# Routing tables built per token tile, the first weight remainders behind the first gather, and a tail that sums expert rows on TensorE

**Trace summary.** The page is one execution under the profiler, slowest core; times in us unless marked ns, Lnnn a source line. Parts: engine busy times, 40 slices in busy tenths (PEclk is TensorE's granted clock), DMA queues, the critical chain, the costliest instruction groups (busy, mean ns, idle before and its releaser), DMA issues.

```text
span 1648.3 us, 22559 instructions
## 1 busy us (share of the span) xinstructions
PE 1524.2 (92%) x6943; PEld 1211.3 (73%) x6944; DVE 1404.3 (85%) x1145; ACT 1029.4 (62%) x833; POOL 202.6 (12%) x137
## 2 busy tenths in 40 slices
PE   1899999468999999999999999999999999999992
PEld 1555577457888888888888888888888888888871
DVE  4498766648999899999999999999999999999987
ACT  1113744236777777777777777777777777777761
POOL 1001542101010000000010000000100000001014
PEclk9998979579999999999999999999999999999996
DMA  9924330755888884778888888889888883888864
GB/s 336 418 109 132 149 106 39 282 222 217 364 362 361 364 360 202 310 323 347 357 360 354 362 359 360 334 336 373 363 361 371 367 368 152 323 364 355 331 248 192
DMA packets 80050, 494.21 MB, mean 300 GB/s; under 512 B 13714, under 2 KB 14454, under 8 KB 26172
## 3 DMA queue, kind: packets, MB, share of 16 engines
q1 hardware_dynamic: 48908, 331.15, 49.1%
q10 hardware_dynamic: 19008, 138.42, 20.9%
q0 software_dynamic: 12112, 24.37, 4.2%
HBM read 489.15 MB, written 25.44 MB: 312 GB/s over the span
## 4 chain that ended last, share of the span: by engine, by line
PE 83%; DVE 9%; DMA 5%; issue 1%; ACT 1%; SPq 1%; DVEq 0%; ACTq 0%; POOLq 0%
PE ps L1531 30%; PE ps L1560 23%; PE ps L1534 15%; DMA w_slots<-in_w_mod 3%; DVE arena L857 2%; PE ps L1507 2%; PE ps L1514 2%; PE ps L1525 2%; PE ps L1284 2%; DMA arena<-h_scratch,cur_tok 2%; PE ps L1406 2%; PE ps L1497 2%; PE ps L1287 1%; PE ps L1550 1%; DVE arena L816 1%
## 5 line engine op out<-in xcount | busy, mean ns | idle before, releaser
L713 ACT ACTIVATE w_ring<-w_slots 128x2048 fp32r<-128x2048 f32 x272 | 521.6, 1919 | 259.1 <-PE ps L1534 168.6
L1095 DVE TENSOR_TENSOR w_ring<-w_slots,w_ring 128x2048 fp32r<-128x2048 f32 x272 | 616.5, 2287 | 75.3 <-ACT w_ring L713 71.1
L1531 PE MATMUL ps<-w_ring,xT 128*128 128x512 f32 x2176 | 554.2, 397 | 0.0
L1531 PEld LDWEIGHTS ps<-w_ring,xT 128*128 128x128 f32 x2176 | 405.0, 189 | 85.2 <-issue 0.3
L1560 PE MATMUL ps<-w_ring,aT 128*128 128x512 f32 x1632 | 383.5, 394 | 0.0
L1560 PEld LDWEIGHTS ps<-w_ring,aT 128*128 128x128 f32 x1632 | 307.0, 188 | 67.2 <-DVE w_ring L1101 0.4
L1101 DVE TENSOR_TENSOR w_ring<-w_slots,w_ring 128x2048 fp32r<-128x2048 f32 x136 | 308.2, 2287 | 25.5 <-ACT w_ring L717 25.5
L717 ACT ACTIVATE w_ring<-w_slots 128x2048 fp32r<-128x2048 f32 x136 | 261.1, 1922 | 62.8 <-PE ps L1534 53.7
L1534 PE MATMUL ps<-w_ring,xT 128*128 128x512 f32 x1088 | 292.0, 390 | 0.0
L1534 PEld LDWEIGHTS ps<-w_ring,xT 128*128 128x128 f32 x1088 | 204.2, 188 | 44.2 <-DVE w_ring L1095 0.5
L477 POOL DMA_INDIRECT ys_scratch<-arena,cur_out x33 | 63.5, 1925 | 901.8 <-ACT arena L708 901.8
(11 more groups left out here) (254 smaller groups left out, 1231.3 us busy)
## 6 DMA issues: line engine op xcount, KB each, us to landing
w_slots<-in_exp_w SPq DMA_DIRECT2D x260, 1024.0 KB, 10.0
w_slots<-in_exp_w ACTq DMA_DIRECT2D x132, 1024.0 KB, 7.1
w_slots<-in_w_mod SPq DMA_DIRECT2D x16, 1024.0 KB, 18.6
w_slots<-in_w_in SPq DMA_DIRECT2D x8, 1024.0 KB, 20.9
w_slots<-in_w_mod SPq DMA_DIRECT2D x16, 512.0 KB, 5.2
w_slots<-ys_scratch SPq DMA_DIRECT2D x4, 2048.0 KB, 11.5
w_slots<-in_w_out SPq DMA_DIRECT2D x4, 1024.0 KB, 4.8
arena<-in_x SPq DMA_DIRECT2D x1, 2048.0 KB, 14.6
```

The costliest lines, as they stand in the source:

```text
L713: nc.scalar.activation(w_ring[:, (k + off) % NRING, HI, :], w1_slots[:, k, :], ACT.Copy).then_inc(h_w1, 1)
L1095: V.tensor_tensor(w_ring[:, r, LO, :], w1_slots[:, k, :], w_ring[:, r, HI, :].bitcast(F32), ALU.subtract).then_inc(d_w1, 1)
L1531: T.matmul(ps[:, n, :], xT[:, x, k, :], w_ring[:, r, HI, 512 * n:512 * n + 512], start=False, stop=False)
```

**Starting point.**

| | before |
|---|---|
| median of three runs | 1650.4 us |
| the profiled execution: time / span | 1650.13 us / 1648.3 us |
| TensorE (PE) busy | 1524.2 us (92%) |
| VectorE (DVE) busy | 1404.3 us (85%) |
| ScalarE (ACT) busy | 1029.4 us (62%) |
| GpSimd (POOL) busy | 202.6 us (12%) |
| chain that ended last | PE 83%, DVE 9%, DMA 5% |
| data moved | 494.21 MB, mean 300 GB/s |

**Computes.**

```python
def moe_ffn(h, router_w, router_b, w1, b1, w2, b2):
    ...
    logits = (hf @ router_w + router_b).astype(jnp.float32)
    top_vals, top_idx = lax.top_k(logits, TOP_K)
    gates = jax.nn.softmax(top_vals, axis=-1)
    ...
    order = jnp.argsort(e_flat)
    ...
    sizes = jnp.bincount(e_flat, length=N_EXPERTS)
    padded = ((sizes + EXPERT_BLOCK - 1) // EXPERT_BLOCK) * EXPERT_BLOCK
    pad_end = jnp.cumsum(padded)
    ...
    block_expert = jnp.minimum(
        jnp.searchsorted(pad_end, jnp.arange(n_blk) * EXPERT_BLOCK, side='right'), N_EXPERTS - 1)
    ...
    ys = lax.map(expert_block, (xs, block_expert)).reshape(P, D)
    y_assign = ys[dest] * g_sorted[:, None].astype(ys.dtype)
    out = jax.ops.segment_sum(y_assign, tok_sorted, num_segments=N)
    return out.reshape(B, S, D).astype(h.dtype)

# in reference():
        x = x + gate2[:, None, :] * moe_ffn(h, router_w[l], router_b[l],
                                            exp_w1[l], exp_b1[l], exp_w2[l], exp_b2[l])
    return _rmsnorm(x, final_norm_g)
```

**Change tried.** Routing: the chain from logits to one-hot, memberships and table entries runs per token tile (route); tile 0 is routed inside the projection loop ahead of the last tile's residual, tiles 1 and 2 ahead of the last router product. Router products alternate between two PSUM banks. Counts and ranks are ordered so that on TensorE all that concerns tiles 0 to 2 stands ahead of tile 3; the block counts come from one comparison and one sum. The experts of the first 8 blocks are computed ahead of v_tables; those of the next 20 behind the first one-hot, those of the last 20 later still. Slot positions and gates are computed behind v_tables. The first gather raises a semaphore (g_first) when GpSimd has issued it; VectorE waits for it ahead of its last block experts and first low parts. The third low part stands behind low_x. In the tail, TensorE adds two of each token's four rows into PSUM with identity products, ScalarE evacuates the last block's result, VectorE does one pair sum and three passes for each tile, and GpSimd does nothing.

```diff
-            def gather(g):
+            def gather(g, first=False):
                 pool.wait_ge(b_idx, g + 1)
                 pool.sem_inc(b_issued, 1)
+                if first:
+                    pool.indirect_dma_start(xg, None, h2_d, bass.IndirectOffsetOnAxis(ap=cur_tok[:], axis=0), bounds_check=S - 1,
+                                            oob_is_err=False, engine_sem=s["g_first"]).then_inc(b_gat, 16)
+                    return
...
-            gather(0)
+            gather(0, first=True)
...
-            for t in range(NT):
-                pool.wait_ge(l_fin[t], 16)
-                y4 = fin_y[t].rearrange("p a (b n) -> p (a b) n", b=2)
-                if t < NT - 1:
-                    nc.gpsimd.tensor_tensor(y4[:, 0:2, :], y4[:, 0:2, :], y4[:, 2:4, :], ALU.add).then_inc(f_pair, 1)
-                else:
-                    nc.gpsimd.tensor_tensor(y4[:, 2, :], y4[:, 2, :], y4[:, 3, :], ALU.add).then_inc(f_pair, 1)
...
-            act.wait_ge(s["v_gexp"], 1)
+            act.wait_ge(s["v_gexp"], NT)
...
+            act.wait_ge(q_w2, last_b * 4 + 4)
+            act.wait_ge(b_sca, last_b * 16)
+            nc.scalar.activation(y_sb.rearrange("p (j n) -> p j n", j=2), ps[:, 4:6, :], ACT.Copy,
+                                 scale=gcol[:, bass.ds(last_b, 1)]).then_inc(f_y, 1)
...
+            def route(t):
+
+                dve.wait_ge(s["m_lg"], t + 1)
+                V.tensor_tensor(lg[:, t, :], ps[:, t % 2, NE * t:NE * t + NE], rb_sb[:], ALU.add).then_inc(s["v_lg"], 1)
+                dve.wait_ge(s["v_lg"], t + 1)
+                link(V.max(v8[:, t, :], lg[:, t, :]))
+                link(V.max_index(i8[:, t, :], v8[:, t, :], lg[:, t, :]))
+                link(V.tensor_copy(i8f[:, t, :], i8[:, t, :]))
+                link(V.tensor_tensor(eq4[:, t, :, :], cst[:, C_IOE:C_IOE + NE, None].to_broadcast(every),
+                                     i8f[:, t, None, 0:TOPK].to_broadcast(every), ALU.is_equal))
+                V.tensor_reduce(memb[:, t, :], eq4[:, t, :, :], AX.X, ALU.add).then_inc(s["v_memb"], 1)
+                V.tensor_tensor(gk[:, t, :], v8[:, t, 0:TOPK], v8[:, t, 0:1].to_broadcast([P, TOPK]),
+                                ALU.subtract).then_inc(s["v_gexp"], 1)
+                link(V.tensor_tensor(tmp4[:, t, :, :], eq4[:, t, :, :], asg[:, t, None, :].to_broadcast(every), ALU.mult))
+                link(V.tensor_reduce(tab_r[:, t, :], tmp4[:, t, :, :], AX.X, ALU.add))
+                dve.wait_ge(s["v_memb"], t + 1)
+                V.scalar_tensor_tensor(tab_r[:, t, :], memb[:, t, :], -float(EMPTY), tab_r[:, t, :], ALU.mult, ALU.add)
+                link(V.tensor_scalar(vtab[:, t, :, 1], memb[:, t, :], cst[:, C_TOK + t:C_TOK + t + 1], None, ALU.mult))
+
             for t in range(NT):
+                if t == NT - 1:
+                    V.memset(vtab[:, :, :, 3], 0.0)
+                    link(V.tensor_copy(slot_no, cst[:, C_SLOT:C_SLOT + P]))
+                    dve.wait_ge(s["c_mod12"], 3)
+                    route(0)
...
+            for t in range(1, NT):
+                route(t)
+
+            dve.wait_ge(s["m_cnt"], 1)
+            link(V.tensor_tensor(nblk4, ps[:, 2, 0:NE, None].to_broadcast([P, NE, NT]),
+                                 cst[:, None, C_THR:C_THR + NT].to_broadcast([P, NE, NT]), ALU.is_gt))
+            link(V.tensor_reduce(nblk, nblk4, AX.X, ALU.add))
+            link(V.tensor_tensor_scan(bend, cst[:, C_ONES:C_ONES + NE], nblk, 0.0, ALU.mult, ALU.add))
+            link(V.tensor_tensor(bstart, bend, nblk, ALU.subtract))
+            link(V.tensor_scalar(bstart, bstart, float(P), 1.0, ALU.mult, ALU.add))
+
+            def block_experts(lo, hi):
+                n = hi - lo
+                link(V.tensor_tensor(cmp_be[:, 0:n, :], bend[:, None, :].to_broadcast([P, n, NE]),
+                                     cst[:, C_IOB + lo:C_IOB + hi, None].to_broadcast([P, n, NE]), ALU.is_le))
+                link(V.tensor_reduce(egf[:, lo:hi], cmp_be[:, 0:n, :], AX.X, ALU.add))
+                link(V.tensor_scalar(egf[:, lo:hi], egf[:, lo:hi], float(NE - 1), None, ALU.min))
+                return V.tensor_copy(egi[:, lo:hi], egf[:, lo:hi])
+
+            block_experts(0, FIRST_BLKS)
+            V.tensor_copy(bendi[:, 0:NE], bend)
+            V.tensor_scalar(bendi[:, NE:NE + 1], bend[:, NE - 1:NE], 1.0, None, ALU.subtract)
+            link(V.tensor_scalar(bendi[:, NE + 1:NE + 2], bend[:, NE - 1:NE], 2.0, None, ALU.subtract))
+            dve.wait_ge(s["g_bf"], 6)
+            V.memset(st[:, 158:159], 0.0).then_inc(s["v_tables"], 1)
+
+            dve.wait_ge(s["m_rank"], 1)
+            link(V.tensor_tensor(pos, ps[:, 3, 0:NT * NE].rearrange("p (t e) -> p t e", t=NT),
+                                 bstart[:, None, :].to_broadcast([P, NT, NE]), ALU.add))
+            link(V.tensor_tensor(pos, pos, memb, ALU.mult))
+            link(V.tensor_tensor(eq4[:], eq4[:], gk[:, :, None, :].to_broadcast([P, NT, NE, TOPK]), ALU.mult))
+            link(V.tensor_reduce(tab_g, eq4[:], AX.X, ALU.add))
+            dve.wait_ge(s["v_tables"], 1)
...
             one_hot(0)
+            link(block_experts(FIRST_BLKS, FIRST_BLKS + 20))
             table(0)
             select(selA, 0, b_selA)
-            for k in range(NRING):
+            dve.wait_ge(s["g_first"], 1)
+            block_experts(FIRST_BLKS + 20, MAXBLK).then_inc(s["v_blocks"], 1)
+            for k in range(2):
                 low_w1(0, k, off=1)
             low_x(0)
+            low_w1(0, 2, off=1)
+            dve.wait_ge(s["v_blocks"], 1)
             dve.wait_ge(st_x1, 16 * NT)
...
-            dve.wait_ge(q_w2, last_b * 4 + 4)
-            dve.wait_ge(b_sca, last_b * 16)
-            V.scalar_tensor_tensor(y_sb, ps[:, 4:6, :].rearrange("p b n -> p (b n)"), gcol[:, bass.ds(last_b, 1)], fin_gate2,
-                                   ALU.mult, ALU.mult).then_inc(f_y, 1)
 
             def finish(t):
                 dve.wait_ge(f_sd, t + 1)
                 link(V.reciprocal(st[:, 8 + t:9 + t], st[:, 4 + t:5 + t]))
                 V.scalar_tensor_tensor(fin_x1[:, t, :], fin_x1[:, t, :], st[:, 8 + t:9 + t], fin_g, ALU.mult, ALU.mult).then_inc(f_o, 1)
 
+            def y_rows(t):
+                return fin_y[t].rearrange("p a (b n) -> p (a b) n", b=2)
+
+            def first_pair(t):
+                dve.wait_ge(l_fin[t], 16)
+                V.tensor_tensor(y_rows(t)[:, 0, :], y_rows(t)[:, 0, :], y_rows(t)[:, 1, :], ALU.add).then_inc(f_base, 1)
+
+            for t in range(2):
+                first_pair(t)
             for t in range(NT):
+                y = y_rows(t)[:, 0, :]
                 dve.wait_ge(f_last, t + 1)
-                V.tensor_tensor(fin_x1[:, t, :], fin_x1[:, t, :], ps[:, 2 * t:2 * t + 2, :].rearrange("p b n -> p (b n)"),
-                                ALU.add).then_inc(f_base, 1)
-            for t in range(NT):
-                if t < NT - 1:
-                    dve.wait_ge(f_pair, t + 1)
-                else:
-                    dve.wait_ge(l_fin[t], 16)
-                y4 = fin_y[t].rearrange("p a (b n) -> p (a b) n", b=2)
-                link(V.tensor_tensor(y4[:, 0, :], y4[:, 0, :], y4[:, 1, :], ALU.add))
-                if t == NT - 1:
-                    dve.wait_ge(f_pair, t + 1)
-                    link(V.tensor_tensor(y4[:, 0, :], y4[:, 0, :], y4[:, 2, :], ALU.add))
-                link(V.tensor_tensor(y4[:, 0, :], y4[:, 0, :], fin_gate2, ALU.mult))
-                if t == 0:
-                    dve.wait_ge(f_base, NT)
-                V.tensor_tensor(fin_x1[:, t, :], fin_x1[:, t, :], y4[:, 0, :], ALU.add).then_inc(f_sum, 1)
+                dve.wait_ge(f_base, t + 1)
+                link(V.tensor_tensor(y, y, ps[:, 2 * t:2 * t + 2, :].rearrange("p b n -> p (b n)"), ALU.add))
+                link(V.tensor_tensor(y, y, fin_gate2, ALU.mult))
+                V.tensor_tensor(fin_x1[:, t, :], fin_x1[:, t, :], y, ALU.add).then_inc(f_sum, 1)
+                if t + 2 < NT:
+                    first_pair(t + 2)
...
             def router(t):
                 pe.wait_ge(s["a_h2T"], t + 1)
+                if t >= 2:
+                    pe.wait_ge(s["v_lg"], t - 1)
                 for k in range(KC):
-                    last = T.matmul(ps[:, 0, NE * t:NE * t + NE], colsT[:, k, part(t)], rw_sb[:, k, :],
+                    last = T.matmul(ps[:, t % 2, NE * t:NE * t + NE], colsT[:, k, part(t)], rw_sb[:, k, :],
                                     start=(k == 0), stop=(k == KC - 1))
-                if t == NT - 1:
-                    last.then_inc(s["m_lg"], 1)
+                last.then_inc(s["m_lg"], 1)
...
+            def count(t):
+                last = T.matmul(ps[:, 2, 0:NE], ones, memb[:, t, :], start=(t == 0), stop=(t == NT - 1))
+                if t == NT - 1:
+                    last.then_inc(s["m_cnt"], 1)
+
+            pe.wait_ge(s["v_x1"], NT)
             for t in range(NT):
```

(30 more changed lines are left out.)

**Outcome.** Run time went down by 1.2%.

The changed kernel takes 1630.86 us (median of four runs, 1628.29 to 1632.63) against 1650.64 us of the kernel before in the same comparison: ratio 0.9883, 95% interval [0.987, 0.9895]. The profiled execution took 1632.63 us, its span is 1630.8 us against 1648.3. It was the slowest of the four timed runs, so the spans differ by 17.5 us where the medians differ by 19.8.

What follows compares the result with a forecast made beforehand. The prediction took the middle blocks as bound by TensorE and both ends as chains in which TensorE waits. From 1650.4 us it took 13 for the head and 7 for the tail: 1630.4, predicted 1630.5 us, 80% range 1625 to 1638.

Steps and rivals of the forecast that it cites:

- 13 us in the head: Head, from the last router product to the first expert product: up starts 13 us earlier.
- One-hot 4.5 us earlier: Head: twelve count products behind the last router product put the first one-hot at about 315.4 us, 4.5 us earlier.
- Landing 9.6 us behind the one-hot: Head: first gather issued by about 320.8 us, only the last w2 loads ahead, no w1 loads; landing near 325.
- The second gather as the undisturbed one: Head: the second gather's issue, 1.02 us, taken as undisturbed, against 6.83 for the first beside VectorE's low parts.
- A wait for the gather's issue (the hold) keeps the low parts away: Head: low parts are held, w1 loads wait for them, and the low parts then just fit before low_x.
- The w2 loads that stand ahead of the gather: Head: only the last of the w2 loads is ahead of the first gather, which lands near 325 us.
- The later blocks only shift: Blocks between head and tail: bound by TensorE, left alone by the change, only shifted in time.
- Tail 7 us less: Tail: VectorE sets the pace at 6.3 us a tile; last finish near 1638.2 against 1645.26, 7 us less.
- The rival with half clock in the tail: Tail at half TensorE clock, gather still slow, head giving only 4.5 us: 1659 us; slower by over 0.2% had chance 0.03.

**Why the prediction was right, and where it was not.**

The forecast was 1630.5 us with 1625 to 1638; measured 1630.86. The sum was 13 us in the head and 7 in the tail.

**What made the kernel faster.** Mainly the first gather of expert rows, for which TensorE waits: from the router's end to the first expert product it now takes 27.08 us in place of 40.24, and the two parts behind that were each shown by undoing them. One is the order: the low parts (the remainders of the first w1 weights, which VectorE computes) now stand behind the gather's issue. With them put back directly behind the selection of its tokens that stretch took 36.40 us, 9.3 more (kernel 1638.66 us); the other is the routing per tile: with the old routing back it took 34.23, 7.2 more (1640.04 us). The prices add to 16.5 and not to 13.2, for both parts shorten the same stretch: with the low parts first the gather waits for its long issue and the w1 loads, and then an earlier start of the w2 loads gains nothing (14.63 us from the issue's start to the use of the rows with the new routing, 14.05 in the kernel before). The third part is the tail, 5.6 us.

**One-hot 4.5 us earlier, bound by the count products on TensorE.** Right, counted from the router's end: 4.7 us. The last count product ended at 310.37 and VectorE idled 2.96 us for it.

**Landing 9.6 us behind the one-hot, from a short issue and a queue without w1 loads.** Right in size, 9.7 us. Both halves were shown. With the low parts first but the w1 loads held back, the issue took 7.56 us and the rows came 4.5 us later; with the w1 loads let go as well, another 4.9. The low parts read two SBUF tensors. The Trainium skill, in GPSIMD Engine Reference, Specifications, says that GpSimd's SBUF interfaces are shared with VectorE, with contention when a VectorE instruction has two SBUF inputs. The trace agrees for an issue that starts while a low part is running: it took 7.56 us, and one that began beside a reduction with one input 1.10.

**The second gather as the undisturbed one.** This reading was wrong, though its number served. A low part ran beside that gather too, but it began 0.31 us behind the start of the issue, which took 1.02 us. The eight profiled executions hold 269 gathers in which a low part began 0.16 to 0.34 us behind the issue's start, and none took more than 1.03 us. The six long issues (6.83, 6.63, 7.56, 7.56, 2.24 and 2.40 us) all started 0.77 to 0.93 us into a running low part, and ended 0.87 to 0.98 us behind the last of the two-input operations that followed one another without a gap. What stretches the issue is a low part that is already running when it starts.

**A wait for the gather's issue (the hold) keeps the low parts away.** Half right. They stayed away, and that is the gain, as the 9.3 us with the low parts first show. But it isn't the wait that does it. With the wait taken away and all three low parts ahead of the row remainder, the kernel took 1627.98 us, its issue still 1.10 us, and the stretch to the first expert product 26.97 us. The work that the change placed there, about 2 us of block experts, already covers the issue, if narrowly: the low parts began 0.1 us behind its end. What the change gains is the order; its wait is only a guarantee.

**The w2 loads that stand ahead of the gather.** The prediction had them in the landing time, but not in the worth of the routing. There they count 2.7 us: with the old routing the rows came 8.03 us behind the issue's start in place of 5.31, though the issue was as short.

**The later blocks only shift.** Nearly: 1.7 us were won there. In the kernel before, the issue of the third gather started inside a low part too and took 6.63 us, and TensorE waited 3.64 us for its landing; in the changed kernel a low part began 0.34 us behind the issue's start, and it took 0.99. Where VectorE stands then differs from kernel to kernel: 2.24 us with the wait taken away, 2.40 with the low parts first. Part of the gain was lost to the clock. Ahead of the second block's first product TensorE idled 2.90 us in both kernels, and over the 13.5 us from there the granted clock was 0.77 in the changed kernel and 1.00 in the one before.

**Tail 7 us less.** Mis-sized: 5.2 us between the two profiled executions, 5.6 against the old tail put back. The part behind the last block's products took 28.3 us where 29.1 was forecast (the tiles start 5.0 to 6.2 us apart, not 6.3). But those products took 13.46 us and not 11.49, since TensorE ran part of them at half clock, and the forecast took their end over from the kernel before. The old tail, put back behind products at half clock in part, ended 52.67 us behind the last block's turn, against 52.23 behind the products at full clock, so it hid nearly all of this. Whether the new tail would have saved 7 us at full clock isn't shown. With the wait taken away those products ended 1.25 us nearer to the turn, and the tail still took 47.09 us in place of 47.04, because VectorE waited 0.92 us for the landing of the fourth tile's rows, for which the sum had no term. The rival with half clock in the tail was thus half real: the clock fell in the last block, in the kernel with the old tail too, and not in the identity products, which kept 0.90 us each (3.60 for four).

**The total came closer than its parts.** The parts measured 13.2, 1.7 and 5.2 us, 20.1 together, but in the profiled executions the router's end came 2.56 us later than before, for no cause that the prediction had; what is left is the 17.5 us between the spans. Of the 2.56 us, 1.6 arose in the last tile's output projection, where the changed kernel had a granted clock of 0.57 from 276 to 280 us and the one before 1.00. The latter had run the third tile's projection slowly instead (0.83 over 258 to 268 us against 1.00), and that cost little, as TensorE then idled 0.23 us for VectorE ahead of the last tile in place of 1.89. All eight profiled executions fall into these two groups. In five the clock fell in the last tile's projection, and the router's end came at 304.3 to 305.2 us, with the old routing put back too (304.91); in three it fell in the third tile's, and the end came at 302.3 to 302.9, two of these with the new routing. So it isn't the new routing. The four runs of the changed kernel themselves have spans of 1626.5 to 1630.8 us, with a mean clock of 0.972 to 0.965. That executions just differ here is likely but not shown, as only one execution of the kernel before was profiled.

**What to carry to other kernels.**

Ahead of a gather that everything waits for, look at two things: whether VectorE work with two SBUF inputs is already running when GpSimd's issue starts, and which bulk loads get into the queues before the issue is over. Independent work in that gap that is through, or has one input, when the issue starts does as well as a wait; here it fitted by 0.03 us, and the wait makes it certain. An earlier signal pays twice when it also starts the bulk loads sooner, so that they are through when the gather comes.

**What the runs showed of the hardware.**

The issue of an indirect DMA of 128 rows took 0.99 to 1.10 us wherever no low part was running at its start (5 first gathers and 269 later ones, a low part beginning 0.16 to 0.34 us behind the start of each of the 269). When it started inside a low part, it ended 0.87 to 0.98 us behind the last of the two-input operations that ran back to back: 7.56 us, twice, beside three low parts of 2.23 us each and a comparison of 0.81, 6.83 and 6.63 beside three low parts, 2.24 and 2.40 beside one. With idle DMA engines the rows of the first gather were used 2.2 us behind the issue's end; with 3 MB of loads sent before that end, 7.1 and 7.2 us. The granted clock was at half for part of the last block's products in the changed kernel and all made from it (12.87 to 13.46 us for 48 records) and not in the one trace of the kernel before (11.49), behind 2.75 us of idle TensorE in each. The idle alone does not decide where the clock falls: behind 2.95 to 3.50 us of idle TensorE ahead of the third tile's output projection it stayed at 1.00 in five executions and had a mean of 0.83 over 10 us in three; in the five it fell behind the next idle, of 1.85 to 1.89 us.
